# Query tiles of a product-key expert layer: one fp32 product or three products of split parts

## The edit

Query tiles 0 and 1 of each layer stay as they are. Tiles 2 to 15 are multiplied as three products of split parts, like the hidden tiles. Their upper halves are copied by ScalarE into the same three `w_hi` buffers: three at once behind `x_hi`, then one at the end of each round from round 2. The lower halves are subtracted by GpSimd (`query_lower`), which signals the new semaphore `qlo_ready`, one of 14 subtractions a layer after another. VectorE's program is unchanged but for the count in its wait on `hi_ready`.

```diff
+Q_PLAIN = 2
+Q_SPLIT = 16 - Q_PLAIN
...
@@ GpSimd @@
             pool.wait_ge(st_out, 64)
 
+            def query_lower(layer):
+
+                for g in range(Q_PLAIN, 16):
+                    n = TILES[f"wq{layer}"] + g
+                    pool.wait_ge(hi_ready, 2 * P * layer + Q_SPLIT * layer + g - Q_PLAIN + 1)
+                    nc.gpsimd.tensor_tensor(lower_of(n), slot(n).rearrange("p c m -> p (c m)"),
+                                            upper_of(g - 16).bitcast(F32), ALU.subtract).then_inc(qlo_ready, 1)
+
+            query_lower(0)
             pool.wait_ge(x_added, 2 * DC)
...
             for n in range(PAGES - 14, PAGES):
                 page_rows(n)
+            query_lower(1)
...
@@ TensorE, peer @@
-                        wt = tile(first + g)
-                        for c in range(DC):
-                            if g == 0:
-                                w.next(xn_part)
-                            last = mm(ps[:, g % 2, 0:T], wt[:, c, :], xn[:, c, :], c == 0, c == DC - 1)
+                        if g < Q_PLAIN:
+                            wt = tile(first + g)
+                            for c in range(DC):
+                                if g == 0:
+                                    w.next(xn_part)
+                                last = mm(ps[:, g % 2, 0:T], wt[:, c, :], xn[:, c, :], c == 0, c == DC - 1)
+                        else:
+                            if g == Q_PLAIN:
+                                pe.wait_ge(xlo_ready, layer + 1)
+                            pe.wait_ge(qlo_ready, Q_SPLIT * layer + g - Q_PLAIN + 1)
+                            wt = (upper_of(g - 16), lower_of(first + g))
+                            for c in range(DC):
+                                for k, (i, j) in enumerate(PASSES):
+                                    last = mm(ps[:, g % 2, 0:T], wt[i][:, c * P:(c + 1) * P], x_half[j][:, c, :],
+                                              c + k == 0, c == DC - 1 and k == 2)
...
@@ VectorE, lower @@
-                    dve.wait_ge(hi_ready, it * 15 + (lo0 + e + 1))
+                    dve.wait_ge(hi_ready, it * 15 + (lo0 + Q_SPLIT * (layer + 1) + e + 1))
...
@@ ScalarE, peer @@
-                    if e >= WHI:
+                    if e >= WHI - Q_SPLIT:
                         act.wait_ge(tile_used, it * 15 + (n - WHI + 1))
                     fn(upper_of(e), slot(n).rearrange("p c m -> p (c m)")).then_inc(hi_ready, 1)
 
+                for e in range(-Q_SPLIT, WHI - Q_SPLIT):
+                    upper(e)
                 for g in range(17):
...
-                    if 16 - WHI <= g < 16:
+                    if Q_PLAIN <= g < 16:
                         upper(g - (16 - WHI))
```

More of the change, by code:

```diff
@@ L493, in build @@
         lo_ready = sem("lo_ready")
+        qlo_ready = sem("qlo_ready")
         xlo_ready = sem("xlo_ready")
```

## What the kernel has to compute

```python
def peer_ffn(x, w_q, sub_keys, u_tab, v_tab):
    ...
    def block(xb):
        q = (xb @ w_q).reshape(PEER_BLOCK, PEER_HEADS, 2, PEER_D_KEY // 2)
        s = jnp.einsum('thcd,cnd->thcn', q, sub_keys).astype(F32)
        s1, i1 = lax.top_k(s[:, :, 0], PEER_TOPK)
        s2, i2 = lax.top_k(s[:, :, 1], PEER_TOPK)
        cand_s = (s1[..., :, None] + s2[..., None, :]).reshape(PEER_BLOCK, PEER_HEADS, n_cand)
        ...
        top_s, top_pos = lax.top_k(cand_s, PEER_TOPK)
        experts = jnp.take_along_axis(cand_e, top_pos, axis=-1)
        gate = jax.nn.softmax(top_s, axis=-1)
        act = jax.nn.gelu(jnp.einsum('thkd,td->thk', u_tab[experts], xb).astype(F32))
        return jnp.einsum('thk,thkd->td', (gate * act).astype(xb.dtype), v_tab[experts])
```

## The kernel as it stood

| | us |
|---|---|
| three timed runs | 2820.39, 2823.25, 2832.82 (median 2823.25) |
| the profiled execution (its span; no other time of it is given) | 2825.5 |
| PE busy | 2723.5 (96%) |
| DVE busy | 1856.3 (66%) |
| ACT busy | 1301.4 (46%) |
| POOL busy | 221.5 (8%) |

### Its profile

How to read it: one execution, slowest core, us unless ns; L and a number is a source line. 1 busy time by engine, 2 the same in 40 slices (tenths; PEclk the granted TensorE clock), 3 DMA queues, 4 the chain that set the end, 5 groups by cost and what they waited for, 6 DMA issues and landing times.

```text
span 2825.5 us, 59737 instructions
## 1 busy us (share of the span) xinstructions
PE 2723.5 (96%) x22390; PEld 2523.9 (89%) x22390; DVE 1856.3 (66%) x3532; ACT 1301.4 (46%) x2631; POOL 221.5 (8%) x319
## 2 busy tenths in 40 slices
PE   7987899999999999999999999999999999999998
PEld 5777689999999999985888888877999999999998
DVE  4656559979996555544755555542997899755554
ACT  2332114467774444433534444431354777644443
POOL 0044100000000000000022222220000000000000
PEclk9999899999999999998989999998999999999999
DMA  4311034544445555562112222222455444455554
GB/s 167 121 52 33 14 134 157 179 162 156 157 156 178 178 181 183 178 218 94 35 60 85 84 86 84 84 74 82 142 181 170 157 158 157 165 179 183 181 179 134
DMA packets 105659, 378.50 MB, mean 134 GB/s; under 512 B 14617, under 2 KB 14874, under 8 KB 104930
## 3 DMA queue, kind: packets, MB, share of 16 engines
q1 hardware_dynamic: 88562, 322.17, 34.2%
q0 software_dynamic: 16880, 53.42, 6.2%
HBM read 371.52 MB, written 4.01 MB: 133 GB/s over the span
## 4 chain that ended last, share of the span: by engine, by line
PE 92%; DVE 5%; issue 1%; ACT 1%; DMA 0%; DVEq 0%; POOL 0%; SPq 0%; ACTq 0%; POOLq 0%
PE ps L733 90%; DVE arena L1419 2%; DVE ring_lo L1419 1%; PE ps L1032 1%; PE ps L1027 1%; PE ps L792 0%; ACT arena L2150 0%; DVE arena L1548 0%; DVE arena L1423 0%; ACT L2150 0%; DVE arena L1434 0%; DMA cst<-in_consts 0%; PE ps L1005 0%; ACT w_hi L2150 0%; DVE arena L1437 0%
## 5 line engine op out<-in xcount | busy, mean ns | idle before, releaser
L1419 DVE TENSOR_TENSOR ring_lo<-ring,w_hi 128x1024 fp32r<-128x1024 f32 x512 | 624.9, 1223 | 397.6 <-ACT w_hi L2150 394.7
L2150 ACT ACTIVATE arena<-ps 128x256 f32<-128x256 f32 (+18 forms) x981 | 397.4, 425 | 866.4 <-PE ps L733 792.2
L2150 ACT ACTIVATE w_hi<-ring 128x1024 fp32r<-128x1024 f32 x512 | 542.3, 1059 | 385.8 <-PE ps L733 384.7
L733 PE MATMUL ps<-x_hi,w_hi 128*128 128x264 f32 x2048 | 592.4, 289 | 2.9 <-DVE ring_lo L1419 2.9
L733 PE MATMUL ps<-x_hi,ring_lo 128*128 128x264 f32 x2048 | 581.9, 284 | 0.0
L733 PE MATMUL ps<-x_lo,w_hi 128*128 128x264 f32 x2048 | 581.6, 284 | 0.0
L733 PE MATMUL ps<-h_lo,w_hi 128*128 128x264 f32 x2048 | 581.6, 284 | 0.0
L733 PE MATMUL ps<-h_hi,ring_lo 128*128 128x264 f32 x2048 | 581.3, 284 | 0.0
L733 PE MATMUL ps<-h_hi,w_hi 128*128 128x264 f32 x2048 | 579.3, 283 | 1.0 <-issue 1.0
L733 PEld LDWEIGHTS ps<-arena 64*64 64x64 f32 (+4 forms) x5452 | 419.6, 160 | 109.5 <-issue 39.3
L733 PE MATMUL ps<-arena 64*64 64x64 f32 (+9 forms) x5452 | 470.3, 253 | 45.4 <-DVEq L1416 30.5
(11 more groups left out here) (154 smaller groups left out, 2374.3 us busy)
## 6 DMA issues: line engine op xcount, KB each, us to landing
ring<-in_wstream SPq DMA_DIRECT2D x608, 512.0 KB, 3.3
arena<-in_cache_t POOLq DMA_DIRECT2D x128, 192.0 KB, 2.7
arena<-in_cache_n POOLq DMA_DIRECT2D x128, 128.0 KB, 2.3
arena<-in_mla_w POOLq DMA_DIRECT2D x1, 3072.0 KB, 10.3
arena<-in_state POOLq DMA_DIRECT2D x4, 512.0 KB, 4.4
out_wkv_s<-arena POOLq DMA_DIRECT2D x4, 512.0 KB, 4.7
arena<-in_consts SPq DMA_DIRECT2D x1, 1408.0 KB
arena<-in_consts POOLq DMA_DIRECT2D x1, 1408.0 KB, 14.1
```

Of the source, the lines that this page charges most:

```text
L733: return nc.tensor.matmul(out, lhsT, rhs, start=start, stop=stop, **kw)
L1419: return v.tensor_tensor(out, a, b, op)
L2150: return nc.scalar.activation(out, in_, func, **kw)
```

## A guess before measuring

VectorE, already behind TensorE in this stage, was taken to turn TensorE's gain into a wait. Per layer 1.6 + 1.7 = 3.3 us, 6.6 in two: 2825.5 becomes 2832.1, less 2.25 for timed runs gives 2830 us; range 2818 to 2842.

## Timing with the edit

The kernel needs nearly the same time, 0.28% more.

The changed kernel takes 2834.8 us (median of 20 runs), the kernel before 2828.5 us in the same comparison (20 runs). The ratio on record is 1.0028, with a 95% interval of 1.0016 to 1.0040 (the two medians alone give 1.0022): a small loss, clear of zero with 20 runs each, and inside what the prediction called no measurable change. The forecast was a ratio of 2829.85 / 2823.25 = 1.0023.

The account below looks back on a forecast made before the run.

Parts of the forecast that it names:

- The main step: Ahead of the hidden tiles: TensorE, free 8 us earlier, waits 9.6 us for VectorE's first lower half, behind five heads.
- The rounds: TensorE's query rounds with split tiles: 3.36 to 3.46 us, taken as 3.4, instead of 4.01; 8.4 us saved a layer.
- the rival of GpSimd as the bound: Query rounds: GpSimd's subtraction sets the rate, deciding from about 4.4 us; at 4.8, some +27 us, 2850; chance 0.09.
- The start: Behind x_hi: three upper-half copies cost nothing; GpSimd waits for x_lo, round 2 starts at 389.9, head 0 as before.
- The late first subtraction: Rival, ahead of round 2: GpSimd's start cost delays everything behind it, 5.8 us in two layers, 2836; chance 0.05.
- The lock: In VectorE's heads: two-input additions wait for GpSimd's subtractions, some 1.5 us at head 0; 2.0 in all, bounds 0 and 6.4.
- The half of the rule: In VectorE's heads: single-input instructions outside the two-port modes do not contend with GpSimd; their cost put at zero.
- The rival in which every instruction waits: VectorE's heads: all instructions wait beside GpSimd, some 40% of the work done, 23 us lost a layer, 2870; chance 0.03.
- The first hidden product: TensorE's first product of the hidden tiles: at 448.65 instead of 447.03, 1.6 us later.
- The clock: TensorE behind its wait: clock at 1.2 GHz at first, 1.7 us of work lost a layer, bounds 0 and twice that.
- The sum: Per layer: 1.6 us for the later first hidden product plus 1.7 for the clock, 3.3; 6.6 in two layers.

Follow-up runs that it names:

- Experiment 1: Changed kernel with VectorE's first lower halves of hidden tiles and its pacing moved from behind head 4 to ahead of it: 2812.98 us, ratio 0.9953.
- experiments 2: Kernel before, all query tiles plain, with the first lower halves of hidden tiles moved ahead of head 4: 2834.57 us, ratio 1.0025.
- e8: Kernel before, all query tiles plain, with lower halves ahead of head 4 and the choices turned after 47 hidden tiles instead of 46: 2828.49 us, ratio 0.9993.
- Experiment 5: Changed kernel with a second GpSimd instruction per tile, multiplying the lower half by ones: 2861.69 us, ratio 1.0106.
- experiment 3: Changed kernel with 75 useless products per layer on TensorE ahead of the first hidden tile: 2832.61 us, ratio 1.0022.
- experiment 4: Changed kernel with GpSimd's subtraction replaced by a fill with zero that reads nothing from SBUF: 2836.23 us, ratio 1.0031.
- e6: Changed kernel with lower halves ahead of head 4 and the choices turned after 47 hidden tiles instead of 46: 2811.28 us, ratio 0.9924.

## Review

### Why the prediction was right

**The main step held.** "The 8 us won by TensorE have become a wait of 9.6 us for VectorE": the wait is 9.82 and 9.80. Experiment 1 shows the cause by taking it away with nothing else changed, and experiments 2 and 8 that the gain so released belongs to the split tiles.

**The rounds** took 3.36 us (3.36 to 3.46). GpSimd's write of the rounded type, for which no row stood, takes 2.39 us, so the rival of GpSimd as the bound was far from its point of decision (4.4). Experiment 5 passed that point and cost 30 us; the rival's estimate was 27.

**The start.** Three upper halves and the wait for `x_lo` cost what was said: round 2 starts 386.48 - 379.76 = 6.72 us behind `x_hi`, at 389.9 - 383.03 = 6.87 by the prediction. Head 0 starts 11.07 us behind it, 0.24 earlier than before. The late first subtraction did not come.

**The lock** was put at 2.0 us, 1.5 of it at head 0 and 0.5 at later heads. It is 2.39 - 0.76 = 1.63 at head 0 and nothing at the next three (0.76 or 0.77). That they fall into step with the subtractions was worked out rightly, but costed as if they arrived a little too early. The half of the rule that the earlier trace rows could not show is now shown: with GpSimd busy for 7.3 of 10.22 us, a head whose instructions other than the two additions have one input each takes 10.22 us against 10.21. The Trainium skill, "SBUF — State Buffer", section "Who interferes with whom", states that a VectorE instruction with two inputs in SBUF contends with GpSimd's reads, and one with a single input outside the two-port modes does not; the trace agrees with both, 2.39 us against 0.76 and 10.22 against 10.21. The rival in which every instruction waits was sized too small: beside 2.41 of 3.4 us 29% of VectorE's time is left, not 40%, which would have cost 27 us a layer and not 23.

**The first hidden product** came 65.16 - 64.00 = 1.16 us later in layer 0 and 1.03 in layer 1 (predicted 1.6). The first lower half starts 443.55 - 379.76 = 63.79 us behind `x_hi`, 1.44 later than before (445.38 - 383.03 = 62.35), which is the lock of 1.63 less the 0.24 by which head 0 starts earlier, to 0.05; of these 1.44 the slack there was before takes 0.28, where the prediction had 0.4.

**The clock** cost 15 products in layer 0 and 20 in layer 1 at 0.22 us instead of 0.12, or 1.5 and 2.0 us (predicted 1.7); experiment 3 gives 1.6 and 2.0 by another way.

**The sum** was 3.3 a layer; it is 2.7 and 3.0. The timed difference, 7.9 us (4.5 to 11.3), is compatible with both.

Not foreseen was what the order of VectorE's work is worth: the prediction named the lower half "behind head 4" as the cause, but did not say that moving it would give the gain. It also left the choices out of sight, which stand so close behind that one head's move makes them late by 1.92 us.

### What to carry to other kernels

When work is taken from the busiest engine, look in its own stage for the next thing that it needs, and see how long that has been ready: 0.3 us of slack on VectorE was all that this change could win, whatever TensorE's 96% said. If the slack is small, the order of the other engine must move together with the change; here neither gave a gain that the timed runs show (1.0028 and 0.9993), and both together gave 0.9924. Such a move shifts the slack to the next meeting point, so read the waits again after each step (46, 47, 48 tiles: 1.92 us late, in time, 1.0 late elsewhere).

### What the runs showed of the hardware that was not expected

A conversion (CAST) on VectorE with one source in SBUF, 128 x 512 from f32 to f16, took 2.58 us beside GpSimd's subtraction, and 0.88 beside the fill of experiment 4; before the change it took 0.42:

```profile
387.31 0.42 DVE L1595 CAST arena<-cst 128x512 f16<-128x512 f32 x1
```

It is hidden here. The other single-input instructions, those of the heads, were not stretched. The Trainium skill, "SBUF — State Buffer", section "Who interferes with whom", states that casts can enter a mode with two ports and can then contend with GpSimd; the trace agrees with 2.58 against 0.42.

The time up to `x_hi` of layer 0, in which the kernels hardly differ, was between 379.45 us (e1) and 390.97 us (e6) in the ten profiles. This is four times what the change did to a stage. It goes with the clock that TensorE was granted on the way. From 0 to 376 us the mean granted clock is 0.96 in the three profiles with the earliest `x_hi` (after, e1, e3), 0.91 in the two with the latest (e5, e6) and 0.93 to 0.95 in the others. From 50 to 100 us TensorE is busy throughout in all ten, and its records show 212 or 213 products at 1.00 of the clock in six of them, and 202 or 203 at 0.93 in the other four (e4, e5, e6, e8). Timed runs agree: of the 32 of the kernel before beside experiments 1 to 4, the shortest (2816.98 us) had a mean of 0.980 and the longest (2838.3) 0.971. Why the clock differs between executions is not shown.
